# Causal mask of key-paired attention tiles: identity matmuls in PSUM in all four tiles, in place of GpSimd's product in tiles 2 and 3

**Trace summary.** The page is one execution under the profiler, slowest core; times in us unless marked ns, Lnnn a source line. Parts: engine busy times, 40 slices in busy tenths (PEclk is TensorE's granted clock), DMA queues, the critical chain, the costliest instruction groups (busy, mean ns, idle before and its releaser), DMA issues.

```text
span 3230.5 us, 51638 instructions; the slowest of 8 cores (3223.3 to 3230.5 us)
## 1 busy us (share of the span) xinstructions
PE 3014.8 (93%) x17728; PEld 1529.7 (47%) x17728; DVE 1963.0 (61%) x2729; ACT 1637.3 (51%) x2117; POOL 1160.2 (36%) x1157
## 2 busy tenths in 40 slices
PE   3999999989889899999999999999899989999997
PEld 0444444556555544444344444446555555444443
DVE  6796783665442357469757858737563424663971
ACT  3452441456766955355346325414567488352542
POOL 7363340332132234146526524314223232340631
PEclk9999999999999999999999999999999999999998
DMA  6444353643323045455437434454442500553634
GB/s 143 72 79 73 59 91 59 105 73 56 64 40 60 2 73 92 69 119 107 82 76 154 74 67 78 82 87 81 73 73 34 85 2 14 93 91 59 124 60 97
DMA packets 72747, 244.17 MB, mean 76 GB/s; under 512 B 8080, under 2 KB 8720, under 8 KB 72496
## 3 DMA queue, kind: packets, MB, share of 16 engines
q0 software_dynamic: 53776, 206.95, 38.3%
q1 hardware_dynamic: 17568, 31.81, 3.3%
q10 hardware_dynamic: 1152, 2.10, 0.2%
HBM read 430.85 MB, written 16.78 MB: 139 GB/s over the span
## 4 chain that ended last, share of the span: by engine, by line
PE 71%; DVE 11%; ACT 7%; issue 6%; POOL 2%; DMA 1%; DVEq 0%; ACTq 0%; SPq 0%; POOLq 0%
PE PS L495 31%; PE PS L540 17%; DVE arena L1093 7%; PE PS L724 5%; ACT arena L1016 5%; PE PS L755 5%; PE PS L467 3%; PE PS L608 3%; PE PS L645 2%; PE PS L680 2%; PE PS L397 1%; PE PS L690 1%; POOL arena L1676 1%; DVE xTs L1093 1%; ACT arena L903 1%
## 5 line engine op out<-in xcount | busy, mean ns | idle before, releaser
L495 PE MATMUL PS<-H,ring 128*128 128x512 bf16 x5632 | 1229.8, 380 | 28.3 <-DVE arena L1093 25.7
L1093 DVE SCALAR_TENSOR_TENSOR arena<-PS,vecs,arena 128x1023 f32<-128x1023 f32 x704 | 890.8, 1278 | 201.5 <-ACT uh L906 121.6
L495 PEld LDWEIGHTS PS<-H,ring 128*128 128x128 bf16 x5632 | 549.3, 98 | 700.4 <-issue 48.4
L903 ACT ACTIVATE arena<-PS,vecs 128x1024 f32<-128x1024 f32 x352 | 423.3, 1203 | 526.8 <-PE PS L495 525.6
L1016 ACT ACTIVATE arena<-PS,kq 128x1024 bf16<-128x1024 f32 (+2 forms) x640 | 591.9, 985 | 150.7 <-PE PS L724 79.6
L1618 POOL TENSOR_TENSOR arena<-arena 128x1024 bf16<-128x1024 f32 x176 | 416.3, 2365 | 596.9 <-ACT arena L889 596.3
L540 PE MATMUL PS<-arena 128*128 128x512 bf16 x2816 | 622.2, 379 | 6.2 <-DMA arena<-wdn 3.8
L540 PEld LDWEIGHTS PS<-arena 128*128 128x128 bf16 x2816 | 275.2, 98 | 339.8 <-issue 9.8
L755 PE MATMUL PS<-arena 128*128 128x129 bf16 x4352 | 353.4, 221 | 28.8 <-POOL arena L1676 17.4
L724 PE MATMUL PS<-arena 128*128 128x512 bf16 (+3 forms) x1280 | 340.3, 348 | 38.1 <-ACT arena L1016 25.2
L755 PEld LDWEIGHTS PS<-arena 128*128 128x128 bf16 x4352 | 286.6, 98 | 151.8 <-issue 75.5
(11 more groups left out here) (122 smaller groups left out, 2527.1 us busy)
## 6 DMA issues: line engine op xcount, KB each, us to landing
ring<-wup POOLq DMA_DIRECT2D x176, 512.0 KB, 5.4
arena<-wdn POOLq DMA_DIRECT2D x64, 704.0 KB, 6.5
xTs<-xT SPq DMA_DIRECT2D x64, 256.0 KB, 8.9
ring<-wk POOLq DMA_DIRECT2D x32, 512.0 KB, 5.4
ring<-wq POOLq DMA_DIRECT2D x32, 512.0 KB, 5.4
ring<-wv POOLq DMA_DIRECT2D x32, 512.0 KB, 6.4
ring<-wo POOLq DMA_DIRECT2D x32, 512.0 KB, 5.8
outT<-xTs SPq DMA_DIRECT2D x56, 256.0 KB, 4.1
```

Source lines behind the costliest of these rows:

```text
L495: m = pe.matmul(bank(2 * p + half), lhsT=w[:, kc, 128 * part:128 * part + 128], rhs=H[half][:, kc, :], start=kc == 0, stop=kc == 7)
L903: act.activation(out=y, in_=PS[:, 1024 * p:1024 * p + 1024], func=AF.Identity, bias=vcol(C_CB + l * 44 + ch), scale=vcol(C_CW + (l * 3 + 2 ...
L1093: return dve.scalar_tensor_tensor(out=out, in0=in0, scalar=scalar, in1=in1, op0=op0, op1=op1)
```

**Timings so far.**

| what | value |
|---|---|
| median of 3 runs | 3231.9 us (3231.89 to 3233.23) |
| profiled execution, its time | 3232.07 us |
| its span, slowest core (core 7) | 3230.5 us; cores 3223.3 to 3230.5 us |
| mean granted TensorE clock, core 7 | 0.990 |
| busy: TensorE / VectorE / ScalarE / GpSimd | 93% / 61% / 51% / 36% of the span |
| chain that ended last | PE 71%, DVE 11%, ACT 7%, issue 6%, POOL 2% |
| in that chain, GpSimd's mask (L1676) | 1% |

**Task.**

```python
def block(args):
    qi, i = args
    s = jnp.einsum('bqchd,bkchd->bchqk', qi, k).astype(jnp.float32) * sm_scale
    qpos = i * Q_BLOCK + jnp.arange(Q_BLOCK)
    mask = kpos[None, :] <= qpos[:, None]
    s = jnp.where(mask, s, jnp.finfo(jnp.float32).min)
    p = jax.nn.softmax(s, axis=-1)
    attn = p[:, 0] - lam_full * p[:, 1]
    return jnp.einsum('bhqk,bkhe->bqhe', attn.astype(v.dtype), v)
```

**Patch.**

`mask_after(t)` is now false for every tile. So the two diagonal units of every pass in tiles 2 and 3 get the two 128x128 identity matmuls that tiles 0 and 1 have (256 more over the run), GpSimd's 128 products are gone, the values wait for the exponential alone, and in tile 3 (which has norms among its passes) GpSimd waits for the first scores of a pass before the squares that it computes there.

```diff
--- before.py
+++ after.py
@@ -160,7 +160,7 @@
 
 def mask_after(t):
 
-    return t >= 2
+    return t > 3
 
 
 def kv_half(t):
```

**Outcome.** The kernel now needs 0.64% less time.

The changed kernel takes 3211.6 us against 3232.2 us (medians of 6 runs each, taken in turn): the ratio is 0.9936, with a 95% interval of 0.9923 to 0.9948. It is faster by about 20.6 us, and the forecast was no change. The profiled spans agree: their mean over the eight cores fell from 3227.0 to 3206.4 us, at a mean granted clock of about 0.99 in both.

A forecast was written before the change was run, and what follows sets the result against it. The prediction took the kernel as a whole to be bound by TensorE, nearly balanced with ScalarE where the change acts. Tile 2's -4 us and tile 3's +3 us summed to -1 us, so 3231 us, range 3225 to 3239 us.

The forecast's parts named there:

- -4 us in tile 2: Tile 2 turns: 0.10 us delay less 0.22 us wait removed, -0.12 us a pass, times 32, about -4 us.
- +3 us in tile 3: Tile 3 turns: shorter wait gains nothing, 0.10 us a pass of added matmuls times 32 adds about 3 us.
- The price of a mask matmul: Diagonal units, read in tile 1: two identity matmuls take TensorE 0.11 us, 0.22 us a pass, 14.1 us over 64 passes.
- The wait in tile 2: Turn of a pass in tile 2: TensorE's 0.22 us wait for GpSimd is lost time, its removal gained whole.
- What the added matmuls cost: Turn of a pass: of 0.22 us added, about 0.12 us disappears and some 0.10 us delays the next pass.
- one gap, ahead of the new scores: Before the new pass's first scores TensorE had stood 0.12 us; about 0.12 us of the added work disappears there.
- the shorter wait buys nothing in tile 3: Tile 3 turns: ScalarE runs two new-pass exponentials back to back for 2.32 us, for which TensorE waits in any case.

The follow-up runs named there:

- both masks: The kernel before with the 256 identity matmuls added in tiles 2 and 3, GpSimd's product and its wait kept: 3236.5 us against 3233.0 us, ratio 1.0011.

**Why the prediction was wrong.**

The forecast was no change (3231 us): -4 us in tile 2 and +3 us in tile 3, from 0.22 us a pass of added matmuls, 0.12 us of it hidden, against a wait for GpSimd of 0.22 us in tile 2 and one worth nothing in tile 3. Measured: 3211.6 us against 3232.2 us, 20.6 us faster, with -14.2 us in the passes of tile 2, -5.1 us in those of tile 3 and -1.3 us elsewhere. The main cause is that the values of the first diagonal unit no longer wait for GpSimd's product, which had held TensorE for 0.38 us when one pass turned into the next. With no mask at all in tiles 2 and 3 the kernel took 3209.1 us against 3233.0 us, so removing product and wait is worth about 24 us; with both masks it took 3236.5 us, so the added matmuls cost about 3 us (0.05 us in each step between passes); with the products back on GpSimd but off TensorE's path it took 3215.4 us, so GpSimd's load is at most some 4 us of the gain. In what follows, a step is the time from VectorE's reciprocal of one pass's output to that of the next. In detail:

- **The price of a mask matmul was right.** Two of them take TensorE 0.11 us, in tile 1 of the kernel before (709.30 to 709.41 us) and in tile 2 of the changed one (910.22 to 910.33 us).
- **The wait in tile 2 was mis-sized, 0.22 for 0.38 us.** The profile's idle figure was taken as the time lost. It counts from the end that the record gives the last matmul, and this end comes late: a pair of 512-column score matmuls is recorded as 0.59 us, but where nothing holds TensorE the next matmul starts 0.43 us after the pair did. 0.81 us from start to start, less 0.43, is 0.38 us, and the step between passes fell by just that with the mask gone (7.44 to 7.06 us). The Trainium skill says in "Perfetto Trace Analysis", section "Tensor Engine Instruction (MATMUL, LD_WEIGHTS)", that a matmul's reported end is an estimate from its size, and not observed. The trace agrees, with 0.16 us between the two readings.
- **What the added matmuls cost was mis-sized, 0.10 for 0.05 us a pass, and it arises in another place.** The forecast let 0.12 us of the 0.22 us disappear in one gap, ahead of the new scores, and took the rest as delay. By starts TensorE stands at two places before: 0.18 us ahead of the last diagonal scores and 0.28 us ahead of the new ones. With the matmuls added it stands 0.07 and 0.23 us, so neither gap is full. What is left comes by ScalarE: the exponential of the first diagonal unit starts 0.80 us behind its scores in place of 0.75 us, and the new scores follow that exponential after 1.15 us in either kernel. With both masks it is 0.80 us too, and with no mask 0.75 us.
- **That the shorter wait buys nothing in tile 3 was false.** It was argued that ScalarE runs two exponentials back to back there and TensorE must wait for them. They were not back to back: the second could only start when its scores were there, and these are issued behind the values that waited for GpSimd. It started 1.21 us after the first, and 1.01 us after it now. These 0.20 us less the 0.05 make the 0.15 us by which the steps of tile 3 fell (8.13 to 7.98 us); without any mask they fell by 0.20 us.
- **The last pass of a tile was left out.** No scores of a next pass stand between the two diagonal units there, and TensorE stood 1.08 us until the product (951.86 + 0.45 to 953.39 us, first two rows below). Afterwards all 18 value matmuls lie in one row of 1.43 us (third row), of which they account for 1.17 us (18 times 0.056 us, and the 0.16 us by which the recorded end is late). These steps fell by 0.97 us in tile 2 (6.43 to 5.46 us) and by 0.89 and 0.73 us in tile 3, 3.6 us in all.
- **So was the effect on VectorE in late passes of tile 2.** Three of the last six steps in each sequence fell from 8.12 to 7.33 us, 0.46 us more than the others, 2.8 us in all.

The last pass of tile 2, timeline, core 5, kernel before:

```profile
951.86 0.61 PE L755 MATMUL PS<-arena 128*128 128x129 bf16 x8
...
953.39 0.96 PE L755 MATMUL PS<-arena 128*128 128x129 bf16 x10 [0.91 <-POOL arena L1676]
```

and the changed kernel:

```profile
946.74 1.43 PE L755 MATMUL PS<-arena 128*128 128x129 bf16 x18
```

And a late pass of tile 2 in the kernel before, timeline, core 5:

```profile
908.54 1.03 POOL L1710 TENSOR_TENSOR sqs<-arena 128x512 bf16<-128x512 bf16 x1
908.71 0.88 DVE L1408 TENSOR_TENSOR arena<-arena,vec 128x4 f32<-128x4 f32 x1
...
911.04 0.61 PE L755 MATMUL PS<-arena 128*128 128x129 bf16 x8 [0.42 <-DVE arena L1093]
```

VectorE's product of 128x4 numbers, 0.16 us in the median, took 0.88 us and ended with GpSimd's square of the keys; VectorE emptied the output bank late, and the values of the next pass waited 0.42 us. Seven of these operations took over 0.5 us in tile 2 of the kernel before, eight with both masks, and none in the changed kernel (core 5). In all five traces, 826 of the 837 that took over 0.25 us ended within 0.03 us of a GpSimd operation that had started before them. The Trainium skill, "SBUF — State Buffer", section "SBUF: two separate sides", says that a VectorE operation with two SBUF inputs and a GpSimd one that reads SBUF exclude each other on a shared port; these rows fit that. With the products back off the path one of these six passes was slow again (8.24 us), the others not, so it seems to depend on when each gets its turn whether the two operations meet. No run isolated it: that these meetings cost the 2.8 us, and why they are gone, is argued, not shown.

The sum by the steps as measured: tile 2, 28 steps of 0.33 us (9.2), plus 2.8, plus two ends of 0.97 us (1.9), makes 13.9 of 14.2 us; tile 3, 28 steps of 0.15 us (4.2) and the ends (1.6), makes 5.8 for 5.1 us, as four of its steps (of 9.20 and 9.78 us) grew by about 0.08 us. Why they grew stays open: with no mask at all they grew by 0.03 us, and no run tried by itself the wait for a pass's first scores that GpSimd has in tile 3 of the changed kernel.

**What to carry to other kernels.**

Where a loop goes around three engines, measure a wait of TensorE from start to start against the same stretch where nothing holds it; the idle figure beside a row understated this one by 0.16 us each time. It made the wait too small here, and the gap for the added work too. An operation of a third engine between an exponential and the matmul that uses it costs its latency also to what stands behind that matmul in the queue: the next scores, and so the next exponential. A few matmuls more on the busiest engine can be nearly free where another one paces it at that point: 0.22 us of them cost 0.05 us a pass here, with TensorE 93% busy over the whole span. Look then for what the engine that sets the pace waits for, as the first exponential on the diagonal did for the mask.

**What the runs showed of the hardware.**

- Back-to-back 128x129 matmuls, each with its own weights, take 56 ns each here (eight in 0.45 us), at a granted clock of 1.00 in tile 3, which is the 2.4 GHz level, and two 128x128 identity matmuls 0.11 us. The Trainium skill, "TensorE: Matmul & The Clock Gate", section "Back-to-back issue gap", gives about 81 ns for 128 columns in a stream with weight loads; the measurement is lower, and decides here.
- Two exponentials of 128x1024 whose scores are both ready start 1.01 us apart though each is recorded as 1.11 us: ScalarE too starts the next before the recorded end of the last, when it has nothing to wait for.
- A 128x4 operation of VectorE took 0.88 us in place of 0.16 us beside a GpSimd operation, and ended 0.02 us after it.
